# Neighbourhood attention without TensorE transposes: 32 by 32 blocks turned on VectorE, carried by GpSimd's DMAs

## The edit

The eight transposes a group-half and the four a head on TensorE go. After a block of queries or keys, VectorE turns `QN` within 32 by 32 blocks into `QB`; 16 DMAs issued by GpSimd (`n_move`) carry the blocks to their partitions in `KG`, first the queries, which ScalarE then copies to `QG` with both gains in one factor (`n_gain`), then the keys into the same place. VectorE turns the probabilities likewise (`n_prob` into `PB`), and 18 DMAs a group (`n_carry`) carry them to `PTN`. The values take two products a head of 160 columns instead of three of 160, 64 and 96. The projections of the last two groups are reordered: queries and keys of both come before the values of both.

```diff
-    for grp in range(4):
-        add("x", a["na_w_qkv_2"], grp * 512, 512, allk, "x", "qk", grp, 0)
-        add("x", a["na_w_qkv_2"], 2048 + grp * 512, 512, allk, "x", "qk", grp, 1)
-        add("x", a["na_w_qkv_2"], 4096 + grp * 512, 512, allk, "x", "v", grp)
+    for grps in ((0,), (1,), (2, 3)):
+        for grp in grps:
+            add("x", a["na_w_qkv_2"], grp * 512, 512, allk, "x", "qk", grp, 0)
+            add("x", a["na_w_qkv_2"], 2048 + grp * 512, 512, allk, "x", "qk", grp, 1)
+        for grp in grps:
+            add("x", a["na_w_qkv_2"], 4096 + grp * 512, 512, allk, "x", "v", grp)
...
-                put(mid, j0 + 10 + 8 * i + t + (grp + i == 0), "n_turn", grp, i, t)
...
+    for grp, j0 in enumerate((448, 472, 496, 512)):
+        put(mid, j0 + 9, "n_move", grp, 0)
+        put(mid, j0 + 17, "n_gain", grp)
+        put(mid, j0 + 17, "n_move", grp, 1)
+        put(mid, (j0 + 28, 540)[grp == 3], "n_carry", grp)
+        for what, j in (("n_score", (j0 + 25, 537)[grp == 3]), ("n_norm", (j0 + 26, 538)[grp == 3]), ("n_prob", (j0 + 27, 539)[grp == 3]),
+                        ("n_out", (j0 + 35, j0 + 35, 536, 548)[grp])):
+            for h in range(4 * grp, 4 * grp + 4):
+                put(mid, j + (h % 4 > 1 and (what == "n_out" or what == "n_prob" and grp < 3)), what, h)
...
             def n_score(h):
...
-                L.wait_ge(S("v_nx"), 4 * grp + 4)
-                mm(out[:, 0:160], q[:, 0:128], k[:, 96:256], True, True)
-                mm(out[:, 160:320], q[:, 128:256], k[:, 0:160], True, True).then_inc(S("p_ns"), 1)
+                L.wait_ge(S("a_ng"), grp + 1)
+                L.wait_ge(S("d_nt"), 512 * grp + 512)
+                mm(out[:, 0:160], q[:, 0:128], k[:, 3:8, :], True, True)
+                mm(out[:, 160:320], q[:, 128:256], k[:, 0:5, :], True, True).then_inc(S("p_ns"), 1)
...
             def n_out(h):
...
-                mm(out[:, 96:256], v[0], P[:, 0:160], True, False)
-                mm(out[:, 96:160], v[1], P[:, 256:320], False, True)
-                mm(out[:, 0:96], v[1], P[:, 160:256], True, True).then_inc(S("p_no"), 1)
+                mm(out[:, 96:256], v[0], P[:, 5:10, :], True, False)
+                mm(out[:, 0:160], v[1], P[:, 0:5, :], False, True).then_inc(S("p_no"), 1)
...
+            def n_gain(grp):
+                L.wait_ge(S("v_gk"), 1)
+                L.wait_ge(S("d_nt"), 512 * grp + 256)
+                if grp:
+                    L.wait_ge(S("p_ns"), 4 * grp)
+                act(QG.rearrange("p h (g n) -> p g h n", n=32)[:, ::-1, :, ::-1], KG.rearrange("p g (h n) -> p g h n", n=32), ACT.Copy,
+                    scale=gqk).then_inc(S("a_ng"), 1)
...
+            def n_prob(h):
+                hh = h % 4
+                L.wait_ge(S("v_np"), h + 1)
+                if h > 3:
+                    L.wait_ge(S("d_np"), 288 * (h // 4))
+                L.e.transpose(PB[:, :, 32 * hh:32 * hh + 32], BAND[h % NBI].rearrange("p (k n) -> p k n", n=32)).then_inc(S("v_pt"), 1)
...
-                    tt(QN[i % 2], p8, bc(nr, 2, 128), ALU.mult).then_inc(S("v_nn"), 1)
...
+                    tt(QN, p8, bc(nr, 2, 128), ALU.mult).then_inc(S("v_nn"), 1)
+                    L.wait_ge(S("v_nn"), i + 1)
+                    if i:
+                        L.wait_ge(S("d_nt"), 256 * i)
+                    L.e.transpose(QB.rearrange("p k (m n) -> p k m n", n=32), QN.rearrange("p m (k n) -> p k m n", n=32)).then_inc(S("v_nt"), 1)
...
+            def n_carry(grp):
+                L.wait_ge(S("v_pt"), 4 * grp + 4)
+                L.wait_ge(S("g_bz"), 1)
+                if grp:
+                    L.wait_ge(S("p_no"), 4 * grp)
+                for p in range(4):
+                    for d in range(4):
+                        load("d_np", PTN[32 * d:32 * d + 32, p:p + 7:6, :], PB[32 * p:32 * p + 32, d + 1:d + 6:4, :])
+                load("d_np", PTN[0:32, 4, :], PB[0:32, 9, :])
+                load("d_np", PTN[96:128, 5, :], PB[96:128, 0, :])
...
+            def n_move(grp, i):
+                L.wait_ge(S("v_nt"), 2 * grp + i + 1)
+                if i:
+                    L.wait_ge(S("a_ng"), grp + 1)
+                elif grp:
+                    L.wait_ge(S("p_ns"), 4 * grp)
+                for p in range(4):
+                    for d in range(4):
+                        dst = KG[32 * d:32 * d + 32].rearrange("p (t c) n -> p t c n", t=2)[:, :, p, :]
+                        load("d_nt", dst, QB[32 * p:32 * p + 32, d, :].rearrange("p (t n) -> p t n", t=2))
```

More of the change, by code:

```diff
@@ L285, in stage @@
             take(("f_out", rest[0]), ("v_fyl", rest[0] + 1))
-        elif name == "n_turn":
-            take(("n_turn",) + rest, ("v_nx", 4 * rest[0] + 2 * rest[1] + rest[2] + 1))
         elif name == "n_score":
             take(("n_score", rest[0]), ("v_nl", rest[0] + 1))
-        elif name == "n_prob":
-            take(("n_prob", rest[0]), ("a_np", rest[0] + 1))
         elif name == "n_out":
@@ L403, in program @@
         VN = ar(4096, 2, D)
[L404 to L408, removed]
+        QN, QB = ar(8192, 8, 128), ar(9216, 4, 256)
+        QG, KG = ar(10240, 4, T), ar(11264, 8, 128)
+        BAND = [ar(14848 + i * 320, 320) for i in range(NBI)]
         BR = [CST[:, C_CM + 224 * i:C_CM + 224 * i + 141] for i in range(NBI)]
-        PTN = [ar(16896 + i * 512, 320) for i in range(2)]
+        PB, PTN = ar(12288, 10, 128), ar(13568, 10, 128)
         SQN = ar(17920, 8, 128)
-        nss, nl, nr = small(128, 8), small(136, 8), small(144, 8)
+        nss, nl, nr, gqk = small(128, 8), small(136, 8), small(144, 8), small(212, 1)
         HD = [ar(4096 + i * 512, 2, T) for i in range(4)]
@@ L694, in f_out @@
                 mm(out[:, 128:256], VF[:, 1, h * 128:h * 128 + 128], PT[:, 256:384], False, True).then_inc(S("p_fo"), 1)
[L696 to L702, removed]
             def n_score(h):
                 grp, hh = h // 4, h % 4
-                q, k = QG[grp % 2][:, hh, :], KG[grp % 2][:, hh, :]
+                q, k = QG[:, hh, :], KG[:, :, 32 * hh:32 * hh + 32]
@@ L722, in n_out @@
+                L.wait_ge(S("d_nt"), 512 * grp + 512)
+                mm(out[:, 0:160], q[:, 0:128], k[:, 3:8, :], True, True)
+                mm(out[:, 160:320], q[:, 128:256], k[:, 0:5, :], True, True).then_inc(S("p_ns"), 1)
             def n_out(h):
-                P = PTN[h % 2]
+                P = PTN[:, :, 32 * (h % 4):32 * (h % 4) + 32]
                 out = take("n_out", h)
-                L.wait_ge(S("a_np"), h + 1)
+                L.wait_ge(S("d_np"), 288 * (h // 4 + 1))
                 L.wait_ge(S("a_nv"), 2 * (h // 4) + 2)
@@ L755, in tensor_engine @@
             work = {"e": gate_value, "turn": turn, "xq": turn_half, "h_score": h_score, "h_far": h_far, "h_out": h_out, "h_turn": h_turn, "f_sums": f_sums, "f_score": f_score,
-                    "f_turn": f_turn, "f_out": f_out, "n_turn": n_turn, "n_score": n_score, "n_prob": n_prob, "n_out": n_out,
+                    "f_turn": f_turn, "f_out": f_out, "n_score": n_score, "n_out": n_out,
                     "spread": spread}
@@ L1033, in n_score @@
                     act(P[:, t, :], P[:, t, :], ACT.Exp, bias=mx[:, t:t + 1], accum_out=sm[:, t:t + 1]).then_inc(S("a_ne"), 1)
[L1035 to L1039, removed]
             def n_out(h):
@@ L1047, in scalar_engine @@
                     "gate": gate, "gate_sq": gate_sq,
-                    "root2": root2, "rb": rb, "e_out": e_out, "n_score": n_score, "n_prob": n_prob, "n_out": n_out}
+                    "root2": root2, "rb": rb, "e_out": e_out, "n_gain": n_gain, "n_score": n_score, "n_out": n_out}
             def beside(what):
@@ L1441, in f_out, with head_gains @@
                    ALU.subtract).then_inc(S("v_fyl"), 1)
[L1443 to L1455, removed]
+            def head_gains():
+                L.wait_ge(S("d_col"), 16)
+                L.e.tensor_scalar(gqk, COL[:, P_QG:P_QG + 1], COL[:, P_KG:P_KG + 1], SCALE, ALU.mult, ALU.mult).then_inc(S("v_gk"), 1)
             def n_score(h):
@@ L1481, in vector_engine @@
                     "xl": turn_half, "gate_sum": gate, "gate_root": gate_root, "gate_res": gate_res, "gate_gain": gate_gain, "n_root": n_root,
-                    "last_half": last_half, "resid": resid, "gained": last_gained, "root2": root2, "n_turn": n_turn, "n_score": n_score, "n_norm": n_norm, "n_out": n_out}
+                    "last_half": last_half, "resid": resid, "gained": last_gained, "root2": root2, "bias0": head_gains, "n_score": n_score, "n_norm": n_norm, "n_prob": n_prob, "n_out": n_out}
             def beside(what):
@@ L1630, in evacuate @@
                     L.wait_ge(S("v_nR"), i + 1)
-                    if i > 1:
-                        L.wait_ge(S("p_nt"), 2 * (i - 2) + 2)
-                    tt(QN[i % 2], p8, bc(nr, 2, 128), ALU.mult).then_inc(S("v_nn"), 1)
+                    if i:
+                        L.wait_ge(S("v_nt"), i)
+                    tt(QN, p8, bc(nr, 2, 128), ALU.mult).then_inc(S("v_nn"), 1)
```

(13 more changed lines are left out.)

## The computation

```python
def neighbourhood_attention(h, w_qkv, q_gain, k_gain, rel_bias, w_o):
    ...
    q, k, v = jnp.split(h @ w_qkv, 3, axis=-1)
    q = rms_norm_2(q.reshape(shp), q_gain)
    k = rms_norm_2(k.reshape(shp), k_gain)
    v = v.reshape(shp)
    ...
    def row_block(r):
        ...
        s = jnp.einsum('bqhd,biqjhd->bhqij', q_r, k_r).astype(jnp.float32) * scale
        s = s + bias[None].astype(jnp.float32)
        p = jax.nn.softmax(s.reshape(B, NA_HEADS, GRID_W, kh * WIN_W), axis=-1)
        p = p.reshape(s.shape).astype(v.dtype)
        return jnp.einsum('bhqij,biqjhd->bqhd', p, v_r)
    ...
    return out @ w_o
```

## Baseline

| what | value |
|---|---|
| time, median of 3 | 2400.33 us |
| profiled execution, its own time / span in the trace | 2400.48 / 2398.7 us |
| TensorE (PE) busy | 2387.8 us (100%) |
| VectorE (DVE) busy | 1524.9 us (64%) |
| ScalarE (ACT) busy | 1219.7 us (51%) |
| GpSimd (POOL) busy | 105.5 us (4%) |
| DMA, mean over the span | 188 GB/s |
| 1310 to 1620 us (the attention): PE / DVE / ACT / POOL busy | 309.82 / 194.01 / 177.86 / 23.89 us |
| the same stretch: granted clock, DMA share | 1.00, 0.56 |
| `n_turn`, `n_prob`: transposes on TensorE | 64 and 64 |
| `bias_rows`, a load of GpSimd: issue to landing, median | 4.2 us |

### One profiled run, no edit

The page is one execution under the profiler, slowest core; times in us unless marked ns, Lnnn a source line. Parts: engine busy times, 40 slices in busy tenths (PEclk is TensorE's granted clock), DMA queues, the critical chain, the costliest instruction groups (busy, mean ns, idle before and its releaser), DMA issues.

```text
span 2398.7 us, 31382 instructions
## 1 busy us (share of the span) xinstructions
PE 2387.8 (100%) x12340; PEld 2046.1 (85%) x12340; DVE 1524.9 (64%) x1788; ACT 1219.7 (51%) x1597; POOL 105.5 (4%) x117
## 2 busy tenths in 40 slices
PE   8999999999999999999999999999999999999999
PEld 7998988788888888888877888888888888888887
DVE  6776865577567657667666655655655554554554
ACT  6555455555445445545565655555443443443442
POOL 0221410000000000000000100000000000000000
PEclk9999999999999999999999999999999999999999
DMA  9566886555655656656655665455566566666564
GB/s 307 153 170 174 167 208 205 167 184 194 202 184 182 206 175 198 201 178 194 214 181 168 188 189 171 157 176 185 184 192 194 182 197 194 192 190 195 186 202 149
DMA packets 327075, 451.74 MB, mean 188 GB/s; under 512 B 14464, under 2 KB 209280, under 8 KB 326288
## 3 DMA queue, kind: packets, MB, share of 16 engines
q1 hardware_dynamic: 324640, 440.52, 58.4%
q0 software_dynamic: 2144, 9.22, 2.4%
q10 hardware_dynamic: 144, 0.01, 0.0%
HBM read 446.54 MB, written 2.10 MB: 187 GB/s over the span
## 4 chain that ended last, share of the span: by engine, by line
PE 99%; DVE 0%; DMA 0%; ACT 0%; issue 0%; POOL 0%; SPq 0%; DVEq 0%
PE main L587 95%; PE aux L587 3%; PE aux L600 1%; PE aux L719 0%; PE aux L701 0%; DMA RAW<-in_w_in 0%; DVE AR L1207 0%; DVE LO L1204 0%; DVE XT L1207 0%; PE aux L685 0%; PE aux L661 0%; DVE AR L1204 0%; PE aux L610 0%; ACT AR L847 0%; ACT HI L847 0%
## 5 line engine op out<-in xcount | busy, mean ns | idle before, releaser
L1204 DVE TENSOR_TENSOR LO<-RAW,HI 128x1024 fp32r<-128x1024 f32 (+2 forms) x833 | 1009.2, 1235 | 622.1 <-ACT HI L847 496.7
L847 ACT ACTIVATE HI<-RAW 128x1024 fp32r<-128x1024 f32 (+2 forms) x833 | 845.2, 1044 | 597.4 <-PE main L587 546.2
L587 PE MATMUL main<-XT,HI 128*128 128x512 f32 x2944 | 711.3, 392 | 0.0
L587 PE MATMUL main<-HI,YT 128*128 128x512 f32 x2240 | 693.0, 389 | 0.0
L587 PEld LDWEIGHTS main<-XT,HI 128*128 128x128 f32 x2944 | 539.4, 188 | 103.6 <-issue 0.2
L587 PEld LDWEIGHTS main<-HI,YT 128*128 128x128 f32 x2240 | 420.6, 188 | 86.8
L587 PE MATMUL main<-HI,XT 128*128 128x512 f32 (+1 forms) x1472 | 456.7, 386 | 6.7 <-DVE LO L1204 6.7
L587 PE MATMUL main<-LO,YT 128*128 128x512 f32 x1120 | 435.8, 389 | 0.0
L587 PEld LDWEIGHTS main<-XT,LO 128*128 128x128 f32 x2944 | 382.2, 191 | 17.3
L587 PE MATMUL main<-XT,LO 128*128 128x256 f32 x2944 | 387.6, 283 | 0.0
L587 PEld LDWEIGHTS main<-HI,XT 128*128 128x128 f32 x1472 | 275.1, 189 | 57.6 <-DVE XT L1207 6.8
(11 more groups left out here) (91 smaller groups left out, 729.4 us busy)
## 6 DMA issues: line engine op xcount, KB each, us to landing
RAW<-in_mlp_w SPq DMA_DIRECT2D x256, 512.0 KB, 4.3
RAW<-in_w_up SPq DMA_DIRECT2D x176, 512.0 KB, 4.8
RAW<-in_na_w_qkv SPq DMA_DIRECT2D x96, 512.0 KB, 4.2
RAW<-in_w_in SPq DMA_DIRECT2D x95, 512.0 KB, 4.5
RAW<-in_w_down SPq DMA_DIRECT2D x88, 512.0 KB, 4.7
RAW<-in_w_out SPq DMA_DIRECT2D x32, 512.0 KB, 4.4
RAW<-in_w_ple_gate SPq DMA_DIRECT2D x32, 512.0 KB, 4.6
RAW<-in_na_w_o SPq DMA_DIRECT2D x32, 512.0 KB, 4.0
```

The lines of the kernel that those rows point to most:

```text
L587: return L.e.matmul(out, l, r, start=start, stop=stop, skip_group_check=True)
L847: return L.e.activation(out, x, f, **kw)
L1204: return L.e.tensor_tensor(out, x, y, op)
```

## A guess before measuring

TensorE was taken to bound the kernel everywhere: 14.1 us off for transposes and 2 us for value products gave 16 us less, 2384 us; 2 us of stalls made it 2386 us, 2382 to 2397 in 8 of 10 cases.

## On the chip

Run time went down by 0.71%.

The changed kernel took 2383.16 us (median of 4 runs, 2382.7 to 2383.35) against 2400.16 us (4 runs, 2399.7 to 2400.35): 17.0 us less, ratio 0.9929, 95% interval 0.9913 to 0.9944. The traced span fell by 17.4 us, from 2398.7 to 2381.3 us.

A forecast was written before the change was run, and what follows sets the result against it.

The forecast's parts named there:

- TensorE bounds the kernel, so what leaves it comes off the time one for one: Whole kernel: TensorE ends the chain for 99% of the span; work added elsewhere is free until TensorE waits.
- 128 transposes at 0.11 us, 14.1 us: Attention on TensorE: removing 128 transposes, 0.11 us each from distances between starts, saves 14.1 us.
- Dropping two short records a head is worth 2 us: Value products on TensorE: two short records of six a head go, saving 0.13 us a head, 2 us in all.
- 2 us of stalls at the last heads, the tight place: Attention's end: last heads' values come one slot later before the output projection, DMA trains share engines with weights; 2 us allowed.
- VectorE's load stays much the same: VectorE: eight transposes of 1024 columns and sixteen of 320 replace sixteen evictions of 512, much the same load.
- A train of 16 or 18 block transfers takes 13 to 14 us and fits into seven or eight slots of 2.7 us each: GpSimd's DMAs: 563 ns an issue, landing some 4 us; a carry needs five slots, so both land before TensorE asks.
- The strongest way to be wrong: Block DMAs cost GpSimd 1 us or more; TensorE waits 5 to 8 us before each group's scores and values; about 2408 us.

## Looking back

### Why the prediction was right, and which of its terms were off

The kernel gained 17.0 us because TensorE, which is busy from end to end, lost 128 transposes and two of the six records of every head's value products (a product of two float32 tiles leaves two records in the trace), 160 of its 12340 records in all, and because the transfers that replaced the transposes land just before TensorE needs them. With 128 unread transposes put back into the changed kernel it took 2397.18 us, 14.0 us more; with the merged value products alone the old kernel took 2397.32 us, 3.0 us less. The two make the whole 17.0 us.

- *TensorE bounds the kernel, so what leaves it comes off the time one for one.* Right: TensorE's busy time fell by 17.4 us, the span by 17.4 us.
- *128 transposes at 0.11 us, 14.1 us.* Right: 14.0 us measured. It was read from the distance between starts (0.79 us for eight and 0.09 us for the product behind them), not from the 0.27 us that each record shows as its duration.
- *Dropping two short records a head is worth 2 us.* This term was too small: 3.0 us by the median times, 2.7 us by the traces. The step that failed took a dropped record at some 0.065 us, about half the mean of 0.12 us, and named no row for it. The traces show 0.135 us for a record of 160 columns and on average 0.11 us for one of 64 or 96: two heads' products took 1.41 us with eight short records and four of 160 columns, and 1.08 us with eight of 160 columns in the same place. So a record with half the columns on average cost four fifths of the price. The Trainium skill, "TensorE: Matmul & The Clock Gate", section "LDWEIGHTS (loading the stationary operand)", says that a weight load costs its number of columns over 1.2 in nanoseconds, and the section "Back-to-back issue gap" that loads and products together set the spacing; for 128 columns that is an estimate of 107 ns a record. The trace agrees with it in the mean of the short records, 0.11 us, and not for those of 160 columns, at 0.135 us.
- *2 us of stalls at the last heads, the tight place.* This was the other term that was off: TensorE waited for nothing new, 0 us. The last group's probabilities landed 3.8 us before its values. Tighter were the values of the first two groups, with 2.8 and 2.4 us to spare, and the last group's scores, with 2.3 us.
- *VectorE's load stays much the same.* Right: 1524.9 us busy before, 1530.6 after. A turn of 128 by 1024 there takes 1.245 us, 0.16 us for 128 columns against TensorE's 0.11, and it leaves the carrying still to do. The Trainium skill, "VectorE: DVE Perf Modes", section "Rules for kernel authors", sends a full 128 by 128 transpose to TensorE where its result may lie in PSUM. Here the measurement decides otherwise: TensorE is the engine that has no time left, and the 14.0 us are its time.
- *A train of 16 or 18 block transfers takes 13 to 14 us and fits into seven or eight slots of 2.7 us each.* The outcome was right, but the room was counted too large. The first train of probabilities took 12.4 us from its first issue to its last landing, at 536 ns an issue. Seven slots are 18.9 us, yet GpSimd first had to wait for VectorE's turn of the probabilities, and from the first issue to the use there were only 15.15 us. So 2.8 us were left instead of some 5.
- *The strongest way to be wrong: an issue of 1 us or more, TensorE waits, about 2408 us.* The mechanism exists, its condition was not met. With twice as many transfers of half the size, and so nearly twice the issue time, the kernel took 2411.12 us in one timed execution, with five waits for the transfers of 19.5 us in all.
- *What the prediction left out: the order of the blocks.* The sum had no term for it. With the old order of the last two groups, and so fewer slots between the last group's transfers and their use, the changed kernel took 2395.4 us, 12.2 us more. The new order saves no work, but most of the gain hangs on it, since without it the last group's transfers came too late twice.

So the forecast gain of 14 us was 3 us short: about 1 us in the value products and 2 us in stalls that didn't come.

### What to carry to other kernels

When one engine is busy from end to end, even a slower way on an idle engine is a gain, and what leaves the busy engine is priced from starts, not from durations, in places with the same work behind them. Then the question is only whether the longer chain lands in time: count issue time plus landing against the time from when its inputs are ready to the use, and reorder independent blocks to make room before counting on it. Merge small matmuls where the columns allow it: here a record of 64 or 96 columns cost 0.11 us, one of 160 columns 0.135 us.

### What the runs showed of the hardware that was not expected

- A wait of TensorE cost more than its length. After the wait of 5.60 us in the kernel with twice as many transfers, the granted clock was 0.50 (the level of 1.2 GHz) in the next 4.1 us, and two heads' value products took 2.07 us from start to next start instead of 0.98. It was not so after every wait: in the kernel with the old order it happened after one of 3.21 us, while after one of 3.26 us the clock stood at 1.00 (1606 to 1610 us) and sixteen records took 2.14 us, nearly the 2.06 us of sixteen in the changed kernel. What sets the two apart is open.
- The block transfers slowed the weight stream without costing time: the attention's projection weights landed 5.2 us after their issue in the median instead of 4.2, and from 1310 to 1620 us ScalarE stood waiting for them for 44.8 us instead of 6.0. In all four kernels with the transfers the weights landed 4.7 to 5.2 us after issue, in the two without them 4.2 and 4.3 us. TensorE, four slots behind, did not wait in the changed kernel.
